# Two leading weight blocks in the third pass, and a wait moved between the two halves of the heads' output products

## What was changed

In pass 3 the first two weight blocks both run on tiles 0 and 1, and then both on tile 2; pass 0 had this order before and keeps it. The weights of the down products of pass 3 are asked for ahead of the units as before. In a head's output, the products of values and scores of all chunks stand ahead of the wait for the scaled states, and the products of scaled state and queries stand behind it; only the first of all has the start flag, and only the last the stop flag.

```diff
+LEAD = [0, 3]
...
-            if first:
-
-                for f in tiles[:2]:
-                    unit(0, f)
-                for f in tiles[:2]:
-                    unit(1, f)
-                unit(0, tiles[2])
-                unit(1, tiles[2])
-                load_dn(0, [state["unit"]])
-            for j in js[2 if first else 0:6]:
+            lead = g == 0 and p in LEAD
+            if lead:
+
+                for j in (0, 1):
+                    for f in tiles[:-1]:
+                        unit(j, f)
+                unit(0, tiles[-1])
+                unit(1, tiles[-1])
+                if first:
+                    load_dn(0, [state["unit"]])
+            for j in js[2 if lead else 0:6]:
                 for f in tiles:
                     unit(j, f)
...
                 w8.wait_ge(*done("scm", i, h))
-                w8.wait_ge(*done("krs", i, h))
-                w8.wait_ge(*done("qr", i, h))
                 bank_free(w8, "ho", i, h)
...
                 for c in range(nch):
                     a, z = c * cl, (c + 1) * cl
-                    pe.matmul(b[:, a:z], vt[:cl, c * 128:(c + 1) * 128], sc[:cl, a:z], start=True, stop=False)
-                    ins = pe.matmul(b[:, a:z], X["k_rel"][:, c * 128:(c + 1) * 128], X["q_rel"][:, a:z], start=False, stop=True)
+                    pe.matmul(b[:, a:z], vt[:cl, c * 128:(c + 1) * 128], sc[:cl, a:z], start=c == 0, stop=False)
+                w8.wait_ge(*done("krs", i, h))
+                w8.wait_ge(*done("qr", i, h))
+                for c in range(nch):
+                    a, z = c * cl, (c + 1) * cl
+                    ins = pe.matmul(b[:, a:z], X["k_rel"][:, c * 128:(c + 1) * 128], X["q_rel"][:, a:z], start=False, stop=c == nch - 1)
                 ins.then_inc(sem["ho"], 1)
```

## The computation

```python
def swiglu(x, w_gate, w_up, w_down):
    return (jax.nn.silu(x @ w_gate) * (x @ w_up)) @ w_down

def hgrn2_recurrence(q, k, v, logf, s0):      # blocks of the sequence; b = cumsum(logf)
    ...
    q_rel = q * jnp.exp(b - ref)
    k_rel = k * jnp.exp(ref - b)
    scores = jnp.where(mask, jnp.einsum('bnthk,bnshk->bnhts', q_rel, k_rel), 0.0)
    o_intra = jnp.einsum('bnhts,bnshv->bnthv', scores, v)
    ...
    def step(s, inp):
        qi, ki, vi, dl = inp
        o = jnp.einsum('bthk,bhkv->bthv', qi, s)
        s = s * jnp.exp(dl)[..., None] + jnp.einsum('bthk,bthv->bhkv', ki, vi)
        return s, o
    ...
    o = o_intra + jnp.moveaxis(o_inter, 0, 1)

def trunk(x, ...):
    for i in range(2):
        x = layer_norm(ALPHA * x + 0.5 * swiglu(x, ...))
        m = hgrn2_mixer(x, ...) if i == 0 else conv_mixer(x, ...)
        x = layer_norm(ALPHA * x + m)
        x = layer_norm(ALPHA * x + 0.5 * swiglu(x, ...))
```

## Baseline

| | |
|---|---|
| median of three runs | 3453.68 us |
| the profiled execution's own time | 3453.6 us |
| its span on the slowest core (core 5) | 3452.1 us |
| spans of the eight cores | 3432.8 to 3452.1 us |
| granted TensorE clock by core | 0.992 to 0.994 |
| TensorE busy | 3337.2 us (97%) |
| VectorE busy | 2155.0 us (62%) |
| ScalarE busy | 1378.5 us (40%) |
| chain that ended last | TensorE 83%, VectorE 5%, issue 5%, DMA 3%, ScalarE 3% |
| TensorE busy, 960 to 1320 us | 349.04 of 360 us |
| TensorE busy, 1320 to 1560 us | 230.35 of 240 us |
| TensorE busy, 1560 to 1960 us | 398.62 of 400 us |
| waits for normalised rows of ScalarE, 1960 to 2300 us | 8.1 us in 2 |
| gate and up weights, 512 KB a load | 6.3 us from issue to landing (median) |

### Profiler output for the unedited kernel

One profiled execution on the slowest core, in us unless ns is written; L12 is line 12 of the kernel. 1 busy time (PEld: TensorE's weight loads), 2 busy tenths in 40 slices (PEclk: granted clock), 3 DMA queues, 4 the chain that ended last, 5 costly groups with the idle time before them and its releaser, 6 DMA issues.

```text
span 3452.1 us, 62198 instructions; the slowest of 8 cores (3432.8 to 3452.1 us)
## 1 busy us (share of the span) xinstructions
PE 3337.2 (97%) x20492; PEld 1867.3 (54%) x20492; DVE 2155.0 (62%) x3439; ACT 1378.5 (40%) x2340; POOL 247.1 (7%) x464
## 2 busy tenths in 40 slices
PE   7999999999999999989999999989999999999998
PEld 4555555555555565555555555545555555554444
DVE  3233655566676554262224899999865899996225
ACT  2111577767676663151112521252563321354113
POOL 0000000000000000000000000000000000000010
PEclk9999999999999999999999999999999999999999
DMA  7445467656543745423343554644344244425443
GB/s 143 71 87 91 74 117 133 103 98 112 102 83 65 126 81 100 74 50 59 55 71 62 86 86 80 83 74 75 67 86 81 49 80 80 69 38 124 86 82 90
DMA packets 91589, 291.13 MB, mean 84 GB/s; under 512 B 12560, under 2 KB 33552, under 8 KB 84880
## 3 DMA queue, kind: packets, MB, share of 16 engines
q0 software_dynamic: 73408, 266.53, 46.3%
q1 hardware_dynamic: 17872, 20.63, 2.0%
HBM read 543.17 MB, written 10.46 MB: 160 GB/s over the span
## 4 chain that ended last, share of the span: by engine, by line
PE 83%; DVE 5%; issue 5%; DMA 3%; ACT 3%; DVEq 0%; ACTq 0%; SPq 0%; POOL 0%; POOLq 0%
PE ps L822 79%; DMA GU<-wgu 2%; PE ps L904 1%; DMA arena<-win 1%; DVE xres L1355 1%; PE ps L874 1%; PE ps L859 1%; DVE xres L1317 1%; DMA xres<-x 1%; DVE xres L1349 1%; DVE xbf L1362 0%; DVE arena L1473 0%; ACT xbf L1076 0%; DVE arena L1554 0%; ACT xres L1084 0%
## 5 line engine op out<-in xcount | busy, mean ns | idle before, releaser
L822 PE MATMUL ps<-xbf,GU 128*128 128x392 bf16 (+2 forms) x10240 | 1852.6, 341 | 51.4 <-ACT xbf L1015 19.2
L822 PEld LDWEIGHTS ps<-xbf,GU 128*128 128x128 bf16 x10240 | 1000.3, 98 | 849.1 <-issue 75.7
L822 PE MATMUL ps<-H,DN 128*128 128x392 bf16 (+2 forms) x5120 | 930.0, 339 | 4.3 <-DVE H L1307 2.6
L1022 ACT ACTIVATE SG<-ps 128x392 f32<-128x392 f32 (+2 forms) x640 | 329.7, 517 | 1467.2 <-PE ps L822 1372.2
L1307 DVE TENSOR_TENSOR H<-SG,ps 128x392 bf16<-128x392 f32 (+2 forms) x640 | 373.6, 585 | 680.2 <-PE ps L822 643.8
L822 PEld LDWEIGHTS ps<-H,DN 128*128 128x128 bf16 x5120 | 497.2, 98 | 400.4 <-issue 11.2
L1554 DVE SCALAR_TENSOR_TENSOR arena<-arena,vecs_sb 128x1152 f32<-128x1152 f32 (+4 forms) x600 | 620.9, 1064 | 8.4 <-ACT arena L1232 3.6
L1317 DVE SCALAR_TENSOR_TENSOR xres<-ps,xres 128x448 f32<-128x448 f32 (+2 forms) x640 | 374.4, 587 | 299.5 <-PE ps L822 296.4
L822 PE MATMUL ps<-xbf,arena 128*128 128x384 bf16 (+4 forms) x2304 | 367.7, 311 | 10.0 <-issue 2.6
L1582 POOL DMA_DIRECT2D GU<-wgu x256 | 135.9, 531 | 2142.0 <-PE ps L822 2031.2
L822 PEld LDWEIGHTS ps<-xbf,arena 128*128 128x128 bf16 x2304 | 188.6, 97 | 163.5 <-issue 18.9
(11 more groups left out here) (119 smaller groups left out, 1752.7 us busy)
## 6 DMA issues: line engine op xcount, KB each, us to landing
GU<-wgu POOLq DMA_DIRECT2D x256, 512.0 KB, 6.3
DN<-wdn POOLq DMA_DIRECT2D x128, 512.0 KB, 10.9
arena<-win POOLq DMA_DIRECT2D x40, 1024.0 KB, 10.2
arena<-wp POOLq DMA_DIRECT2D x24, 512.0 KB, 6.1
arena<-wout POOLq DMA_DIRECT2D x10, 1024.0 KB, 9.7
xres<-x SPq DMA_DIRECT2D x4, 896.0 KB, 13.7
y<-xres SPq DMA_DIRECT2D x8, 448.0 KB, 2.6
xres<-x SPq DMA_DIRECT2D x4, 784.0 KB, 18.9
```

The costliest lines, as they stand in the source:

```text
L822: ins = pe.matmul(out, left(k), right(k), start=k == 0, stop=k == 7)
L1022: act.activation(sg_at(p, j, f), bank("gate", p, j, f)[:, :n], AF.Silu).then_inc(sem["silu"], 1)
```

## On the chip

The edit hardly moved the run time (-0.25%).

The changed kernel takes 3444.77 us in the median, against 3453.01 us of the kernel before, timed beside it: a ratio of 0.9975 with a 95% interval from 0.9964 to 0.9985, 8.2 us less.

A forecast was written before the change was run, and what follows sets the result against it. The prediction took TensorE to bound the kernel at both places. It summed 4.3 us at the start of pass 3 and 3 us in the heads to 7.3 us less, forecasting 3446.0 us, range 3439 to 3454.

The forecast's parts named there:

- TensorE's idle time sets the end: Whole kernel: TensorE is busy 97% of the span with its products unchanged, so only idle time before its instructions can be won.
- A second weight block on the two finished tiles fills the wait for the third tile: Start of pass 3: 32 products, about 5.3 us, fill the 8.69 us wait; 1 us comes back, 4.3 us won.
- The heads: Heads' outputs: first products run inside 24 waits for scaled states, hiding 4.5 us at most; some returns, 3 us taken.
- The third block's weights land in time: Start of pass 3: weights are used sooner, but landing takes 6.3 us in the median and a block lasts 8 us.
- The side on which it could have been slower: Convolution: shifted taps and weight loads bring back waits of the size of 8.1 us, giving 3461 us; chance of slower 0.07.

## Review

### Why the prediction was right, and where its sizes were off

The prediction was 7.3 us less from two places (3446.0 us, range 3439 to 3454; the sum itself gives 3446.4); measured were 8.2 us less, 3444.77 us. The main cause: TensorE, 97% busy and in front of everything, was given work to do inside two kinds of wait, and each brings about half. With the heads' products alone the ratio to the kernel before was 0.9981, the mean core span over all executions was 4.2 us shorter, and in the profiled execution the heads ended 4.2 us earlier. With the leading blocks alone the mean core span was 4.1 us shorter, and in the profiled execution the heads ended as before and the rest was 4.8 us shorter.

- **TensorE's idle time sets the end.** Held. The changed kernel has the same 20492 products and the same busy time (3337.6 us, 3337.2 us before), and it is shorter by what TensorE no longer waits: behind the heads' end, the listed waits of TensorE fell from 41.3 to 34.7 us on the mean core, where the time fell by 6.3 us.
- **A second weight block on the two finished tiles fills the wait for the third tile (tile 2) at the start of pass 3: 5.3 us of work, of which 1 us comes back.** Held, at its size. The wait fell from 8.69 to 4.29 us, by 4.4 us where 4.3 was forecast. The 1 us is 0.96 us in the trace: two multiplications of 0.56 us landed in the middle of the normalisation on VectorE. The change of ScalarE's table, which the prediction named beside them, was there (1.28 us) and held up nothing: VectorE stood idle nowhere in that stretch. By the mean core spans this half brought 4.1 us, against 4.3 forecast.
- **The clock was left out of the sum.** After the wait of 8.69 us TensorE resumed at half clock, 1.2 GHz, and after one of 4.29 us it still does: the granted clock of the 4 us behind it was 0.50 on the slowest core. Averaged over the eight cores, 3.6 us at half clock lay behind the wait before and 4.2 us after; half of each, 1.8 and 2.1 us, is lost work, so the shorter wait won nothing there. When a third leading block closed the wait for the tile, the clock stayed at 1.00 on six cores; on the two others it fell after waits of 2.5 and 3.0 us for weights. The Trainium skill, in "TensorE: Matmul & The Clock Gate", Part 1, says that the slow clock is the default and activity releases it; by that a shortened wait need not save its slow stretch, and the traces agree.
- **The heads: 13.0 us in 24 waits for the scaled states, at most 4.5 us to be hidden, of which 1.5 come back, 3 us kept.** This is the step that missed, by its size, and the missed term is what comes back. Between two kernels with the same order of products, of which one has the wait in front and one behind the first products, the 48 outputs took 34.5 and 30.3 us: 4.2 us hidden, under the ceiling of 4.5. The mean core spans of these two differ by 4.0 us (standard error 0.6), so little came back, and against the kernel before the heads brought 4.2 us. The give-back that was forecast does exist, in the wait for the keys, but it grew by 0.8 us and not by 1.5. The ceiling counted the listed waits alone, and these are too few: measured from start to start, 28 of the 48 outputs began late, by 17.5 us together (16.6 to 17.7 on the eight cores). A listed wait begins only where the product ahead is said to end: one 128x392 product is listed with 0.33 us, though the next starts 0.17 us behind it (1513.25 and 1513.42 us in the changed kernel).
- **That the wait's place is what counts, and not the order of the products,** was assumed. Shown: with the products in the new order and the wait in front of all of them, the ratio was 0.9994 (0.9983 to 1.0005) and the waits were 13.3 us in 24. The order saves 1.5 us within the outputs (36.0 to 34.5 us), and no time shows it. The single start flag per bank goes with the new order: the Trainium skill, in "PSUM — Partial Sum Buffer", The four PSUM rules, says that the flag clears the written-marks of a whole bank, so a start flag on a later chunk, behind other chunks' first products, would have their second products overwrite rather than add. No run here tries that.
- **The third block's weights land in time, since a block lasts 8 us and a load 6.3.** Held: no wait for weights stands at the start of pass 3 in the changed kernel. With three leading blocks it no longer holds, and 1.1 to 3.0 us appear, by core: the three slots are all taken until the first block has seen tile 2.
- **The side on which it could have been slower,** new waits of the convolution from a shifted order, did not come: from 1560 to 1960 us TensorE is busy for 398.62 us before and after, and from 1960 to 2300 us the waits for normalised rows of ScalarE are 6.4 us in 2, where they were 8.1 us in 2.

Left open: in the profiled executions the changed kernel gained 6.3 us behind the heads' end and the leading blocks alone 4.8. All listed waits of TensorE there are 34.7 us in the changed kernel and 36.1 us with the leading blocks alone (means of eight and of four cores). They differ in the waits for gate and up weights, 3.2 against 4.4 us (4.8 before), and for normalised rows of ScalarE, 9.1 against 9.9 us (10.0 before). One execution of each does not tell whether that is the change or scatter: the kernel with the heads' products alone, which is not changed there, waits 5.5 us for these weights. Over all executions too the two halves add up to 8.3 us and the whole to 9.7, with a standard error of 0.8 us on the difference.

### What to carry to other kernels

Where the limiting engine waits for the last input of a group, ask which of its instructions need that input and put all others ahead of the wait, within the group (the first halves of sums ahead of the wait for the second halves' input) and across groups (a second weight block on the tiles that are ready). The work has a measurable size, so the gain is the smaller of wait and work, less what its own followers (here two multiplications of 0.56 us) delay the awaited result. Look at the start times as well as at the wait rows, and do not count on a clock bonus from a wait that only shrinks: here 4.29 us in place of 8.69 brought none. Check too that the buffers allow the longer lead: with three slots, a third leading block opened a wait of 1.1 to 3.0 us for weights.

### What the runs showed that I had not expected

- The wait row counts less than the wait. Before, with 24 waits of 13.0 us listed, 28 outputs started later than their usual step, by 17.5 us together.
- A wait that is half as long brought no less slow clock: with 8.69 us of wait, 4.9 of the 8.5 us at half clock lay inside the idle time, and with 4.29 us only 0.5 of 4.7 (means of eight cores), so the lost work was 1.8 and 2.1 us. Closing the wait for the tile kept the clock at 1.00 on six cores of eight.
- Some of a hidden wait moves one instruction on: added over the 48 outputs, the step from the last product to the instruction behind it took 4.4 us before and 6.3 us with the heads' products alone, on the mean core.
